# Second passes for crowded experts, and the last static pairs inside the loop of a routed mixture of experts

## The diff under test

The router may choose up to eight experts from the seventh on (the first six are loaded before the routing is known) that have more than 64 rows. The chosen ones are moved to pairs 3 to 6, which take the static passes t = 3, 9, 15 and 21, and each of these is followed by a second pass on the same buffers for rows 65 to 128. The static part is now 28 pairs with 4 second passes (`NS` = 32). The loop's round takes two pairs as before, and its first two are static pairs 28 and 29; whatever rows are left over (rows of the first six experts beyond 64, rows beyond 128, more than eight crowded experts) come after them. Static pairs 30 and 31 run behind the loop. The count of rounds is (left-over rows + 511) / 256, rounded down, where it was (rows in further blocks + 255) / 256, at least 1. All weight loads from the fourth on take the expert's number from the router's table. The h1 tiles of the end are loaded into another buffer group.

```diff
-MORE = 8
-PAIRS = NBLK // 2 + 2
+AHEAD = 2 * GROUPS
+DOUBLES = (3, 9, 15, 21)
+EXTRA = len(DOUBLES)
+OVER_PAIRS = NBLK // 2 - N_EXP // 2
+MORE = OVER_PAIRS // 2 + 1
+PAIRS = N_EXP // 2 + EXTRA + OVER_PAIRS
+OVER_AT = N_EXP // 2 + EXTRA
...
-            st.link(ts(cnt[:, :], iota[:, 0:64], float(BS), None, ALU.mult))
+            row = lambda t: t[:, :, :].rearrange("p a b -> p (a b)")
+            late, need, runs, chosen, pos = row(ein2), row(g_eq), row(g_key), row(ein), e_hot[:, 0, :, :].rearrange("p a b -> p (a b)")
+            FIRST_OVER = BS * 2 * OVER_AT
+            JUMP = BS * (N_EXP - AHEAD - 1)
+            st.link(ts(late, iota[:, 0:64], float(AHEAD), None, ALU.is_ge))
             dve.wait_ge(count_ready, 1)
...
             st.link(ts(padded[:, :], be[:, :], float(-BS), None, ALU.add))
-            st.link(nc.vector.tensor_tensor_scan(pend[:, :], ones[:, 0:64], padded[:, :], 0.0, ALU.mult, ALU.add))
-            st.link(tt(pstart[:, :], pend[:, :], padded[:, :], ALU.subtract))
+            st.link(stt(out=need, in0=padded[:, :], scalar=1.0, in1=late, op0=ALU.is_ge, op1=ALU.mult))
+            st.link(nc.vector.tensor_tensor_scan(runs, ones[:, 0:64], need, 0.0, ALU.mult, ALU.add))
+            st(ts(cnt[:, :], runs, float(2 * EXTRA), None, ALU.min))
+            st(stt(out=chosen, in0=runs, scalar=float(2 * EXTRA), in1=need, op0=ALU.is_le, op1=ALU.mult))
+            st.settle()
+            st(tt(pos, iota[:, 0:64], cnt[:, :], ALU.subtract))
+            st(stt(out=padded[:, :], in0=chosen, scalar=float(-BS), in1=padded[:, :], op0=ALU.mult, op1=ALU.add))
+            st.settle()
+            st(stt(out=pos, in0=late, scalar=cnt[:, 63:64], in1=pos, op0=ALU.mult, op1=ALU.add))
+            st(nc.vector.tensor_tensor_scan(pend[:, :], ones[:, 0:64], padded[:, :], 0.0, ALU.mult, ALU.add))
+            st.settle()
+            st(stt(out=need, in0=runs, scalar=float(AHEAD - 1), in1=pos, op0=ALU.add, op1=ALU.subtract))
+            st(tt(pstart[:, :], pend[:, :], padded[:, :], ALU.subtract))
+            st.settle()
...
+            st.link(stt(out=need, in0=pstart[:, :], scalar=float(FIRST_OVER - BS - JUMP), in1=chosen, op0=ALU.add, op1=ALU.mult))
+            st(stt(out=padded[:, :], in0=pstart[:, :], scalar=float(FIRST_OVER - BS), in1=need, op0=ALU.add, op1=ALU.subtract))
+            st(stt(out=runs, in0=chosen, scalar=float(-BS), in1=need, op0=ALU.mult, op1=ALU.add))
...
             rank = lp[:, 0, :].rearrange("p (t e) -> p t e", t=DT)
+            st(tt(slot[:, :, :], rank, over(cnt[:, :]), ALU.add))
             st(stt(out=big[:, :, :], in0=rank, scalar=float(BS), in1=over(padded[:, :]), op0=ALU.is_ge, op1=ALU.mult))
-            st(tt(slot[:, :, :], rank, over(cnt[:, :]), ALU.add))
+            st(stt(out=big_2[:, :, :], in0=rank, scalar=float(2 * BS), in1=over(runs), op0=ALU.is_ge, op1=ALU.mult))
             st.settle()
             st.link(tt(slot[:, :, :], slot[:, :, :], big[:, :, :], ALU.add))
+            st.link(tt(slot[:, :, :], slot[:, :, :], big_2[:, :, :], ALU.add))
...
-            st.link(ts(be[:, :], pend[:, :], C[:, CONST["block_start"]:CONST["block_start"] + 1], None, ALU.is_le))
+            st.link(stt(out=be[:, :], in0=pos, scalar=C[:, CONST["main_pos"]:CONST["main_pos"] + 1], in1=iota[:, 0:64], op0=ALU.is_equal, op1=ALU.mult))
+            st.link(stt(out=be[:, :], in0=pend[:, :], scalar=C[:, CONST["over_start"]:CONST["over_start"] + 1], in1=be[:, :], op0=ALU.is_le, op1=ALU.add))
...
-            st.link(ts(be[0:1, 0:1], pend[0:1, 63:64], float(4 * BS - 1), float(4 * BS), ALU.add, ALU.max))
+            st.link(ts(be[0:1, 0:1], pend[0:1, 63:64], float(8 * BS - 1), None, ALU.add))
             st.link(nc.vector.tensor_copy(pairs_i[:, 0:1], be[0:1, 0:1]))
             st.link(ts(blk_expert[:, P:P + 1], pairs_i[:, 0:1], 8, None, ALU.arith_shift_right))
...
-        MORE_GROUPS = (2, 0)
-        USED = [len(range(g, NP_, GROUPS)) for g in MORE_GROUPS]
-        BEFORE = {NP_ - GROUPS + q: q for q in range(2)}
+        TAIL = NP_ - 4
+        plain = [t for t in range(NP_) if t not in DOUBLES]
+        pair_at = dict(zip(plain, list(range(GROUPS)) + list(range(GROUPS + EXTRA, NP_))))
+        pair_at.update({t: GROUPS + i for i, t in enumerate(DOUBLES)})
+        passes = [(pair, t) for t in range(TAIL) for pair in [pair_at[t]] + [NP_ + i for i, d in enumerate(DOUBLES) if d == t]]
+        NS = len(passes)
+        last_of = {t: s for s, (_, t) in enumerate(passes)}
+        coming = [pair for pair, _ in passes] + [TAIL, TAIL + 1]
+        assert NS % 2 == 0 and [pair_at[TAIL + i] for i in range(4)] == [TAIL + i for i in range(4)]
+        LOOP_GROUPS = [(TAIL + q) % GROUPS for q in range(2)]
+        LOOP_USES = [(TAIL + q) // GROUPS for q in range(2)]
+        BEFORE = {last_of[TAIL + q - GROUPS]: q for q in range(2)}
+        LAST_GROUPS = ((TAIL + 2) % GROUPS, LOOP_GROUPS[0])
         wa_free, wb_free = ([sem(f"{n}_free{q}") for q in range(2)] for n in ("wa", "wb"))
-        assert NP_ % GROUPS == MORE_GROUPS[0] and (NP_ + 1) % GROUPS == MORE_GROUPS[1]
 
         def rest(eng, body):
             n = eng.value_load(blk_expert[0:1, P:P + 1], min_val=1, max_val=MORE)
             with eng.Fori(0, n) as i:
                 for q in range(2):
-                    body(2 * i + NP_ + q, i + NP_ // 2, q)
+                    body(2 * i + NS + q, i, q)
             return n
 
-        y_at = lambda t: wa[(0, 1, 4, 5)[t // 2]][:, (t % 2) * 2 * DM:(t % 2 + 1) * 2 * DM]
+        y_at = lambda t: wa[t // 2][:, (t % 2) * 2 * DM:(t % 2 + 1) * 2 * DM]
...
+            def load(a_free, b_free, a_before, b_before, g, at):
+                e = [sp.value_load(blk_expert[0:1, bass.ds(at + u, 1)], min_val=0, max_val=N_EXP - 1) for u in range(2)]
                 for u in range(2):
                     s = 2 * g + u
                     if u == 0:
-                        sp.wait_ge(a_free, before)
-                    sp.dma_start(wa[s], w13[experts[u], :]).then_inc(wa_loaded[s], 16)
+                        sp.wait_ge(a_free, a_before)
+                    sp.dma_start(wa[s], w13[bass.ds(e[u] * P, P), :]).then_inc(wa_loaded[s], 16)
                 for u in range(2):
                     s = 2 * g + u
                     if u == 0:
-                        sp.wait_ge(b_free, before)
-                    sp.dma_start(wb[s], ew2[experts[u], :]).then_inc(wb_loaded[s], 16)
-
-            for p in range(GROUPS, NP_):
-                load(ap_ready, yp_ready, p - GROUPS + 1, p % GROUPS, [slice((2 * p + u) * P, (2 * p + u + 1) * P) for u in range(2)])
-
-            def more(p, i, q):
-                e = [sp.value_load(blk_expert[0:1, bass.ds(2 * p + (u - N_EXP), 1)], min_val=0, max_val=N_EXP - 1) for u in range(2)]
-                load(wa_free[q], wb_free[q], i + 1 - NP_ // 2, MORE_GROUPS[q], [bass.ds(e[u] * P, P) for u in range(2)])
-
-            n = rest(sp, more)
-            sp.wait_ge(ap_ready, NP_)
+                        sp.wait_ge(b_free, b_before)
+                    sp.dma_start(wb[s], ew2[bass.ds(e[u] * P, P), :]).then_inc(wb_loaded[s], 16)
+
+            for t in range(GROUPS, TAIL):
+                gone = last_of[t - GROUPS] + 1
+                load(ap_ready, yp_ready, gone, gone, t % GROUPS, 2 * pair_at[t])
+            n = rest(sp, lambda p, i, q: load(wa_free[q], wb_free[q], i + 1, i + 1, LOOP_GROUPS[q], 4 * i + 2 * (TAIL + q)))
+            gone = last_of[TAIL + 2 - GROUPS] + 1
+            load(ap_ready, yp_ready, gone, gone, LAST_GROUPS[0], 2 * NP_ - 4 + 2 * OVER_PAIRS)
+            load(wa_free[0], wb_free[0], n + 1, n + 1, LAST_GROUPS[1], 2 * NP_ - 2 + 2 * OVER_PAIRS)
+            sp.wait_ge(wa_free[1], n + 1)
             for k in range(DT):
                 sp.dma_start(h1_at[:, k, :], h1[k]).then_inc(h1_loaded, 16)
             for u in range(2):
-                sp.wait_ge(stored[u], 16 * n + 16 * NP_ // 2)
+                sp.wait_ge(stored[u], 16 * n + 16 * (NS // 2 + 1))
...
+            for s in range(NS):
+                q = s % 2
+                pool.wait_ge(xp_ready, s + 1)
+                gather(tok_id[:, coming[s + 2]:coming[s + 2] + 1].bitcast(U32), q)
+                if s == GROUPS:
+                    for u in range(2):
+                        note_rows(idx, TAIL + u, u)
+                        note_rows(last_idx, TAIL + 2 + u, u)
+                    pool.wait_ge(rows_in, 8)
+                    n = pool.value_load(blk_expert[0:1, P:P + 1], min_val=1, max_val=MORE)
+                    pool.dma_start(table[:, bass.ds(2 * n, 2), :], last_idx[:, :, :]).then_inc(last_kept, 16)
+                pool.wait_ge(y_low, s + 1)
+                pool.wait_ge(y_high, s + 1)
+                scatter(y_id[:, coming[s]:coming[s] + 1].bitcast(U32), q)
+            pool.wait_ge(last_kept, 16)
+            n = rest(pool, body)
             for q in range(2):
-                nc.gpsimd.tensor_copy(idx[:, q, 0:1], tok_id[:, NP_ + q:NP_ + q + 1]).then_inc(rows_in, 1)
```

(124 more changed lines are left out.)

## The computation

```python
N = B * S                                   # 1024 tokens
g_sel = jnp.argmax(g_logits, axis=-1)       # one group of 8 experts
top_p, top_j = lax.top_k(e_prob, TOP_K)     # two experts of that group
expert_id = g_sel[:, None] * EXPERTS_PER_GROUP + top_j
counts = jnp.bincount(expert_id.reshape(M), length=N_EXPERTS)      # M = 2048 rows
padded = ((counts + MOE_BLOCK - 1) // MOE_BLOCK) * MOE_BLOCK      # blocks of 64 rows
...
def expert_block(args):
    xb, e = args                            # 64 rows, one expert
    h = jax.nn.silu(xb @ w1[e]) * (xb @ w3[e])
    return h @ w2[e]
y_pad = lax.map(expert_block, (x_pad, block_e)).reshape(m_pad, D)
y = jax.ops.segment_sum(y_pad * w_buf[:, None], tok_buf, num_segments=N + 1)[:N]
```

## The kernel as it stood

| | us |
|---|---|
| median of three runs (3282.02 to 3290.59) | 3287.12 |
| span of the profiled execution | 3282.5 |
| PE busy | 3008.9 (92%) |
| DVE busy | 1732.1 (53%) |
| expert stage, from the first product (2710.90) to the end of the last pass (3243.6) | 533 |
| passes in it (count of the product L4697 of DVE, one for each pass) | 34 |

### One profiled run, no edit

The page is one execution under the profiler, slowest core; times in us unless marked ns, Lnnn a source line. Parts: engine busy times, 40 slices in busy tenths (PEclk is TensorE's granted clock), DMA queues, the critical chain, the costliest instruction groups (busy, mean ns, idle before and its releaser), DMA issues. The chain is left out here.

```text
span 3282.5 us, 47327 instructions
## 1 busy us (share of the span) xinstructions
PE 3008.9 (92%) x19310; PEld 2191.8 (67%) x19310; DVE 1732.1 (53%) x2467; ACT 1089.9 (33%) x1715; POOL 642.0 (20%) x599
## 2 busy tenths in 40 slices
PE   7999889998999999999999998999899979887886
PEld 6778568886788877887777775666678753332333
DVE  5666545455877777345977784555444341111113
ACT  4333332233433334233554434555432121000000
POOL 0121011211466655110222220000001001111110
PEclk9999999999999999999999999999999989999997
DMA  3332441213222224655222233000174459999997
GB/s 133 122 134 91 140 141 29 80 32 135 95 79 78 77 77 139 195 167 170 79 86 88 85 109 106 18 28 23 46 246 149 166 232 402 423 423 423 424 420 311
DMA packets 142799, 525.59 MB, mean 160 GB/s; under 512 B 20112, under 2 KB 54608, under 8 KB 123640
## 3 DMA queue, kind: packets, MB, share of 16 engines
q1 hardware_dynamic: 100736, 398.95, 32.8%
q0 software_dynamic: 36576, 112.27, 9.4%
q10 hardware_dynamic: 5272, 11.35, 0.9%
HBM read 438.45 MB, written 101.87 MB: 165 GB/s over the span
## 5 line engine op out<-in xcount | busy, mean ns | idle before, releaser
L4697 DVE TENSOR_TENSOR ex_h<-ex_ap,ex_s 128x256 f32<-128x256 f32 x34 | 14.4, 424 | 336.3 <-ACT ex_s L4663 336.3
L53 PE MATMUL in_acc<-in_x_hi,in_w_hi 128*128 128x512 f32 x432 | 174.5, 404 | 16.9 <-DVE in_x_lo L1275 14.9
L54 PE MATMUL in_acc<-in_x_lo,in_w_hi 128*128 128x512 f32 x432 | 168.9, 391 | 0.0
L55 PE MATMUL in_acc<-in_x_hi,in_w_lo 128*128 128x512 f32 x432 | 168.9, 391 | 0.0
L53 PE MATMUL ff_acc<-ff_rest,have_w_hi 128*128 128x512 f32 x400 | 157.9, 395 | 1.5 <-DVE have_w_lo L1858 1.5
L55 PE MATMUL ff_acc<-ff_rest,have_w_lo 128*128 128x512 f32 x400 | 157.0, 392 | 0.0
L54 PE MATMUL ff_acc<-ff_rest,have_w_hi 128*128 128x512 f32 x400 | 156.0, 390 | 0.0
L53 PE MATMUL ff_acc<-have_early,have_w_hi 128*128 128x512 f32 x368 | 144.7, 393 | 6.9 <-PEq L30 5.3
L55 PE MATMUL ff_acc<-have_early,have_w_lo 128*128 128x512 f32 x368 | 144.0, 391 | 0.0
L54 PE MATMUL ff_acc<-have_early,have_w_hi 128*128 128x512 f32 x368 | 143.9, 391 | 0.0
L1852 DVE TENSOR_TENSOR have_w_lo<-have_w_raw,have_w_hi 128x1024 fp32r<-128x1024 f32 (+1 forms) x56 | 64.3, 1148 | 127.3 <-ACT have_w_hi L1545 127.3
(11 more groups left out here) (815 smaller groups left out, 8080.9 us busy)
## 6 DMA issues: line engine op xcount, KB each, us to landing
wide_b_lo<-in_w SPq DMA_DIRECT2D x24, 2048.0 KB, 39.3
wide_a_lo<-in_ew SPq DMA_DIRECT2D x46, 1024.0 KB, 38.2
wide_a_hi<-in_w SPq DMA_DIRECT2D x22, 2048.0 KB, 36.0
wide_b_hi<-in_w SPq DMA_DIRECT2D x22, 2048.0 KB, 35.1
wide_w<-in_ew SPq DMA_DIRECT2D x22, 1024.0 KB, 38.2
have_w_raw<-in_w_in SPq DMA_DIRECT2D x37, 512.0 KB, 3.5
have_w_raw<-in_w_down SPq DMA_DIRECT2D x32, 512.0 KB, 3.7
s_proj<-in_o_buf POOLq DMA_DIRECT2D x30, 512.0 KB, 3.1
```

The lines of the kernel that those rows point to most:

```text
L53: pe.matmul(out, w_hi, x_hi, start=first, stop=False, skip_group_check=reopened)
L54: pe.matmul(out, w_hi, x_lo, start=False, stop=False, skip_group_check=reopened)
L55: return pe.matmul(out, w_lo, x_hi, start=False, stop=last, skip_group_check=reopened)
L4697: nc.vector.tensor_tensor(h[:, :], ap_[:, FE:2 * FE], s1[:, :], ALU.mult).then_inc(h_ready, 1)
```

## Measured

Change in run time: -0.71%.

The changed kernel took 3262.78 us (median of four runs, 3261.43 to 3264.09), the kernel before beside it 3284.57 us (median of four): a ratio of 0.9929, 95% interval 0.9917 to 0.994. The profiled execution took 3263.1 us with a span of 3261.5 us.

The account below looks back on a forecast made before the run. From the eighth pass the expert stage was taken as bound by weight loads, not TensorE. Saved loads 33 us, less router 4 and end 3, gave 26 us: 3262 us predicted, between 3252 and 3285.

Parts of the forecast that it names:

- All rows beyond an expert's 64th fit into the second passes: Expert stage: if so, one round and 32 pairs loaded, not 34; rows left over would give two rounds and 3294 us.
- The second passes are free: Expert stage: four second passes cost TensorE 49 us, one per six pairs with 25 us spare; DMA engines stay busy.
- the spare time: TensorE in the load-bound expert stage: a pair costs 16.6 us, undisturbed passes 12.36 us, so some 4 us spare per pair.
- Two pairs for 33 us: Expert stage's weight loads: two pairs fewer at 16.6 us each take 33 us from the path that sets the end.
- The router's 4 us reach the end in full: Router: about 12 more steps of 0.25 us and two of about 0.7 us delay the end by some 4 us.
- The end costs 2 to 4 us more: Kernel's end: last scatter carries a full pass and last static pairs' rows are fetched late, 2 to 4 us.
- a DMA share of 0.76: Before the first buffers come free: DMA engines already have gaps (0.76), so the router's delay reaches the end in full.

## Looking back

### Why the prediction came true, and which of its terms were off

The kernel went from 3284.57 to 3262.78 us, against 3262 us forecast. The main cause is the one that was named: two pairs of expert weights, 12.59 MB, are not loaded a second time, in a stage that lasts as long as its DMA engines need. With two pairs put back into the changed kernel, in a round that holds no rows, it took 3287.5 us and the gain was gone; counted from a fixed instruction of the router that lies ahead of the change (the mark, in what follows), the two pairs cost 28.7 us, and the change as a whole had saved 27.2 us.

**All rows beyond an expert's 64th fit into the second passes: right, but a bet.** That the loop would make a single round was assumed and not read from a row; 32 pairs were loaded instead of 34, so no row was left over. There were few of them: with the gathers of the second passes taken out, the queue of gathers and scatters carried 0.03 MB less (112.24 against 112.27), fewer than ten rows of 4 KB. So the kernel before loaded 12.59 MB of weights again for fewer than ten rows.

**The second passes are free: right.** The forecast set one second pass of 12.4 us for every six pairs against 25 us of spare TensorE time in them. In the stage that waits for loads TensorE is busy for 425 of 481 us where it was 423 of 511, and the DMA engines stay full (416 GB/s against 417). With the four passes taken out, the time from the mark to the end is 587.3 us, against 586.9 us with them. Their rows are too few for this to say anything of the traffic of a full second pass.

**It matters where the passes stand: not said in so many words, but implied by the spare time.** The kernel before, with the same two loads left out and its two passes left at the end, took 3284.18 us, a gain of only 0.21% (0.09 to 0.33). There the last product that waits for a load started 30.6 us earlier, and 27.4 us of this went to the two passes that ran bare behind it. Saving the loads pays only with the second passes moved under other loads; the two parts of the change are worth little alone, for with the passes moved and the loads put back the time was that of the kernel before, too (3287.5 us against 3287.04).

**Two pairs for 33 us: too much, 29.5 us.** The forecast took the pitch of a pair, 16.6 us, from the 248.56 us that 15 pairs took. The queues of the weights (first row) and of the gathers and scatters (second) moved this in that stretch of the kernel before (packets, MB, share of the DMA engines):

```profile
q1 hardware_dynamic: 8883, 97.15, 92.6%
q0 software_dynamic: 4320, 7.87, 8.3%
```

So the pitch also holds 0.52 MB of rows for each pair, 1.2 us at the 423 GB/s of the stretch. These do not go away with the two pairs, whose passes held almost none: the queue of gathers and scatters carries 112.27 MB in both kernels. And 97.15 MB are the weights of 15.4 pairs and not of 15, since the stretch begins and ends with loads under way, which is another 0.4 us for each pair. The weights alone are 12.59 MB at 423 GB/s, 29.8 us; from the first load into a buffer that a pass has freed to the last product with a first matrix the two traces differ by 29.5 us (510.7 against 481.2). The Trainium skill bears on the rate: "DMA: Bandwidth & Descriptors", section "Where 436 GB/s comes from", puts the ceiling of a core's 16 ports at 435 GB/s. The trace's 423 GB/s lies 3% under that; by that page there is hardly a faster load to be had here, only fewer bytes. The same section also says that the memory's side binds loads into the buffers, at about 358 GB/s; the trace does not agree, with 423 GB/s over 248.56 us, and the measurement decides.

**The router's 4 us reach the end in full: wrong, 1 us at most.** The added steps took what was forecast: the slots are ready 3.9 us later, counted from the mark. But the start of the stage waits for the gathers of the first rows, which share the DMA engines with the weights that are loaded ahead. GpSimd's rows of the first two gathers, kernel before:

```profile
2697.86 1.07 POOL L4476 DMA_INDIRECT ex_xb<-s_u_tok,tok_id  x1 [30.07 <-issue]
2699.23 1.03 POOL L4476 DMA_INDIRECT ex_xb<-s_u_tok,tok_id  x1 [0.30 <-issue]
```

and changed kernel:

```profile
2706.81 1.07 POOL L4514 DMA_INDIRECT ex_xb<-s_u_tok,tok_id  x1 [32.78 <-DVEq L4459]
2708.18 1.03 POOL L4514 DMA_INDIRECT ex_xb<-s_u_tok,tok_id  x1 [0.30 <-issue]
```

The load that waits for both gathers is issued at 2705.51 us before and at 2713.19 after, 6.3 and 5.0 us behind the start of the second gather: 1.3 us of the delay go there. The DMA engines were fuller around these gathers before (0.94 of them busy from 2695 to 2705 us) than after (0.74 from 2705 to 2715), which fits gathers that meet fewer weights when they come later; no run isolates it. Another 1.2 us go ahead of the gathers. They start 29.46 and 32.17 us behind the mark, 2.7 us later and not 3.9; after the change they wait for the router (DVEq in the row), before the change they waited for something that the profile doesn't name, by the code the stores of the rows that are to be gathered. So 1.4 us reach the first transpositions and 1.1 us the first load into a freed buffer. The kernel before with 13 repeated steps in the router shows the same without the rest of the change: slots 3.9 us later, first transpositions 1.3 us, end 0.1 us. The step that failed is the reading of a DMA share of 0.76: gaps in the DMA engines are no proof that the router was the last thing waited for.

**The end costs 2 to 4 us more: too much, about 1.2 us.** The last scatter takes 2.65 us with the rows of a static pass, and took 2.12 us with the few rows of the loop; the last product with a first matrix took 8.80 us where it was 7.10, and the pieces between come out a little shorter.

**What the total hides.** The three misses (loads 3.5 us too many, router 3 us and end 2 us too much) nearly cancel: 26 us forecast from the terms, 27.2 measured from the mark. By the medians the gain is 21.8 us against the four runs of the kernel before taken beside it, and 24.3 us against 19 runs of it (3287.04 us). That the profiled executions differ by 21.0 us only is due to the stages ahead of the router, which the change does not touch and in which the mark moved between 2668.4 and 2677.6 us over six executions. Why they move is open. So the agreement of the time to 1 us is luck in part, with the three misses and the stages ahead in it, while the 27 us are the change's own.

### What to carry to other kernels

Count the rows before weights are loaded for them: here two pairs of experts were loaded again for fewer than ten rows. In a stage that is bound by loads, price a saved load by its own bytes at the measured rate, not by the pitch of the loop, which holds traffic that stays. A second use of loaded weights is free only where the engine has time to spare while other loads run: the same bytes saved with the passes left at the end gave 3 us, with the passes moved among the loads 27. And when two executions are compared, count from an instruction ahead of the change, since the untouched stages can differ by more than the terms in question.

### What the runs showed of the hardware that was not expected

With the second passes among the loads the granted clock in the stretch from 2845 to 2896 us is 1.00 of full speed (2.4 GHz) where it was 0.90: TensorE, busy for 48.5 of 51 us, does not wait for weights in this stretch and stays at its upper level, and the undisturbed products of a pass take 6.87 us where those behind a wait take 7.09 to 8.80. Where the changed kernel still waits, the clock still falls (0.93 from 2900 to 2950 us). With the second passes taken out, the clock was 0.90 in the stretch from 2830 to 2880 us, and 0.94 over the whole of the stage that waits for loads:

```profile
2830.00:2880.00 50.00, 39.82 (x172) 14.62 (x170) 7.02 (x9) 4.03 (x9) 6.06 (x6) 0.90 1.01 425
2722.00:3202.00 480.00, 394.69 (x1768) 148.43 (x1766) 72.53 (x93) 41.62 (x93) 64.83 (x74) 0.94 1.00 417
```

The rows are of the busy table of the kernel without second passes (columns: span, PE, PEld, DVE, ACT, POOL, clock, DMA share, GB/s). The DMA engines are as full there, and TensorE is busy for 394.7 of 480 us, against 424.6 of 481 with the second passes and a clock of 0.97. Four passes thus add 30 us to TensorE's busy time, where four undisturbed ones take 47.6 us (6.87, 1.02, 0.37 and 3.65 us for the parts of one). This fits the other passes being faster in return, more of them with products of 6.87 us. The faster clock gained nothing in the end (586.9 us from the mark in the router against 587.3), as the loads set the time.

Passes without rows are not without traffic in the counters of memory traffic: two more passes, put into the changed kernel with all their rows skipped, raised the bytes written from 102.89 to 103.94 MB, half a megabyte or 128 rows of 4 KB for each pass, and the bytes read by 1.05 MB beyond the weights that were loaded with them (439.50 against 425.86 MB, 12.59 of it weights). The queue that carries gathers and scatters shows no such growth (112.27 and 112.28 MB), so its bytes, and not these counters, tell how many rows were moved. No run here tells whether the skipped rows cost time.
